# Reading 64 modulation slots of 1 MB as 32 pairs of 2 MB, into the same four buffers

**Trace summary.** The page is one execution under the profiler, slowest core; times in us unless marked ns, Lnnn a source line. Parts: engine busy times, 40 slices in busy tenths (PEclk is TensorE's granted clock), DMA queues, the critical chain, the costliest instruction groups (busy, mean ns, idle before and its releaser), DMA issues.

```text
span 946.7 us, 8598 instructions; the slowest of 8 cores (933.9 to 946.7 us)
## 1 busy us (share of the span) xinstructions
PE 702.2 (74%) x2954; PEld 333.7 (35%) x2954; DVE 355.6 (38%) x493; ACT 110.5 (12%) x205; POOL 47.8 (5%) x90
## 2 busy tenths in 40 slices
PE   1372989599589986998995966465767687767676
PEld 1331434247256553586432322121222222222121
DVE  0776776777974668644202003040300000000002
ACT  5500000230101122132012100000000011000001
POOL 2034000000100001000000000000000000000000
PEclk9685999897669988899997998889699999999999
DMA  8999999999999999999999999999999999999993
GB/s 263 319 313 321 331 336 340 335 328 330 312 342 337 336 314 337 337 332 330 329 338 338 340 329 340 339 333 336 341 337 335 339 340 337 336 335 337 341 326 107
DMA packets 43648, 308.31 MB, mean 326 GB/s; under 512 B 4883, under 2 KB 5267, under 8 KB 7059
## 3 DMA queue, kind: packets, MB, share of 16 engines
q1 hardware_dynamic: 36964, 264.67, 83.2%
q0 software_dynamic: 6048, 41.95, 13.7%
q10 hardware_dynamic: 594, 1.14, 0.5%
HBM read 307.21 MB, written 0.52 MB: 325 GB/s over the span
## 4 chain that ended last, share of the span: by engine, by line
DMA 42%; PE 23%; SPq 20%; DVE 9%; issue 4%; ACT 2%; DVEq 0%; POOL 0%; POOLq 0%; ACTq 0%
SPq L413 18%; DMA araw<-w_ada 13%; DMA raw<-w_split 11%; DMA raw<-w_proj 9%; DMA extra<-w_split 7%; PE ps L1191 5%; DVE acc L758 4%; PE ps L1420 3%; PE ps L1429 3%; PE ps L1225 3%; PE ps L1206 2%; DVE acc L771 2%; PE ps L1246 2%; SPq L386 2%; DMA xn<-x 1%
## 5 line engine op out<-in xcount | busy, mean ns | idle before, releaser
L771 DVE SCALAR_TENSOR_TENSOR acc<-araw,csil,acc 128x2048 f32<-128x2048 f32 x52 | 122.2, 2349 | 61.7 <-DMA araw<-w_ada 59.4
L1420 PE MATMUL ps<-extra,cat 128*64 128x512 f32 x352 | 92.0, 649 | 46.4 <-DMA extra<-w_split 43.9
L1067 DVE TENSOR_TENSOR hid<-sil,ps 128x256 f32<-128x256 f32 x11 | 4.6, 421 | 269.6 <-PE ps L1477 269.6
L1163 PE MATMUL ps<-hp,raw 128*128 128x512 f32 x192 | 90.4, 627 | 17.2 <-DVE hp L820 17.2
L758 DVE SCALAR_TENSOR_TENSOR acc<-araw,csil,acc 128x512 f32<-128x512 f32 (+1 forms) x90 | 84.8, 942 | 27.6 <-DMA araw<-w_ada 19.7
L1420 PE MATMUL ps<-raw,cat 128*64 128x512 f32 x184 | 53.1, 707 | 32.0 <-DMA raw<-w_split 32.0
L1420 PEld LDWEIGHTS ps<-extra,cat 128*64 128x64 f32 x352 | 26.8, 145 | 103.1 <-issue 102.5
L1163 PEld LDWEIGHTS ps<-hp,raw 128*128 128x128 f32 x192 | 37.8, 202 | 65.2 <-issue 65.2
L1225 PE MATMUL ps<-raw,hw 128*64 128x256 f32 x256 | 41.3, 482 | 20.5 <-DMA raw<-w_proj 20.5
L1420 PE MATMUL ps<-araw,cat 128*64 128x512 f32 x168 | 40.2, 602 | 18.4 <-DMA araw<-w_split 18.4
L1429 PE MATMUL ps<-extra,hid 128*64 128x512 f32 x160 | 38.7, 601 | 14.2 <-DMA extra<-w_split 14.2
(11 more groups left out here) (282 smaller groups left out, 763.7 us busy)
## 6 DMA issues: line engine op xcount, KB each, us to landing
araw<-w_ada SPq DMA_DIRECT2D x88, 1024.0 KB, 13.8
extra<-w_split SPq DMA_DIRECT2D x75, 1024.0 KB, 33.4
araw<-w_split SPq DMA_DIRECT2D x38, 1024.0 KB, 34.3
raw<-w_proj POOLq DMA_DIRECT2D x34, 1024.0 KB, 17.4
raw<-w_split SPq DMA_DIRECT2D x34, 1024.0 KB, 33.6
raw<-w_proj POOLq DMA_DIRECT2D x8, 768.0 KB, 12.1
raw<-w_ada SPq DMA_DIRECT2D x6, 1024.0 KB, 34.0
xn<-x SPq DMA_DIRECT2D x4, 1024.0 KB, 13.9
```

Of the source, the lines that this page charges most:

```text
L771: V.scalar_tensor_tensor(out=dst[:], in0=src[:], scalar=csil[:, k:k + 1], in1=dst[:], op0=ALU.mult, op1=ALU.add).then_inc(ada_acc, 1)
L1163: last = pe.matmul(ps[f][:], w[:, k, f * P:(f + 1) * P], hT[:, kt, :], start=(kt == 0), stop=(kt == KT - 1))
L1420: last = pe.matmul(bk[c:c + OWN, 0:CH], stat, wbuf[BUF[NPROJ + z]][:, k * CH:(k + 1) * CH], start=(first and k < 2), stop=(last_ and k >= ...
```

**Starting point.**

| | before |
|---|---|
| median of 3 runs | 951.3 us |
| profiled execution, its own time | 948.26 us |
| profiled execution, span of the slowest core | 946.7 us |
| TensorE matmul busy | 702.2 us (74%) |
| VectorE busy | 355.6 us (38%) |
| mean DMA rate, one core | 326 GB/s |
| bytes moved, one core | 308.31 MB |
| DMA packets, one core | 43648 |
| `araw<-w_ada` loads: count, median from issue to landing | 88, 13.8 us |

**Task.**

```python
mod = silu(c) @ w_ada + b_ada            # w_ada is 2048 x 12288 f32, 100 MB
sh1, sc1, gt1, sh2, sc2, gt2 = split(mod, 6)
h = rmsnorm(x, g_norm1) * (1.0 + sc1) + sh1
x = x + gt1 * hybrid_mixer(h, positions, w_in, b_gates, w_conv, ..., w_out)
h = rmsnorm(x, g_norm2) * (1.0 + sc2) + sh2
x = x + gt2 * swiglu(h, w_gate, w_up, w_down)
return rmsnorm(x, g_final)
```

**Patch.** The first 64 slots are laid out in memory as 32 pairs, with both slots of a pair behind each other in each partition. The buffers `araw` become halves of two buffers `atwo` of 16 KB per partition. One transfer of 2 MB fills such a buffer. It is issued when both slots that the buffer held are used up, and it counts on the semaphore of the pair's first slot; VectorE waits on that semaphore for either slot. VectorE's arithmetic, the bytes and the order of the slots stay as they were, and slots from 64 on are still loaded one at a time.

```diff
+TWOS = ADA_END[1]                                     # 64
+LEADER = [n - n % 2 if n < TWOS else n for n in range(N_ADA)]
...
-        araw = [sb(f"araw{i}", [P, SLOT]) for i in range(ADAS)]
+        atwo = [sb(f"atwo{i}", [P, 2 * SLOT]) for i in range(ADAS // 2)]
+        araw = [atwo[i // 2][:, i % 2 * SLOT:(i % 2 + 1) * SLOT] for i in range(ADAS)]
...
-                    sp.dma_start(dst[:], a["w_ada"][row]).then_inc(done, 16)
+                    sp.dma_start(dst[:], a["w_ada"][row - TWOS]).then_inc(done, 16)
...
-            for n in range(EARLY_ADA):
+            for n in range(0, TWOS, 2):
+                if n >= ADAS:
+                    sp.wait_ge(ada_acc, n - ADAS + 2)
+                sp.dma_start(atwo[n % ADAS // 2][:], a["w_twos"][n // 2]).then_inc(ada_ld[ABUF[n]], 16)
+            for n in range(TWOS, EARLY_ADA):
                 for i in MIX_AHEAD.get(n, ()):
                     mix_load(i)
                 if n >= ADAS:
                     sp.wait_ge(ada_acc, n - ADAS + 1)
                 ada_load(n)
...
-                    dve.wait_ge(ada_ld[ABUF[n]], 16 * ABUF[:n + 1].count(ABUF[n]))
+                    m = LEADER[n]
+                    dve.wait_ge(ada_ld[ABUF[m]], 16 * sum(ABUF[i] == ABUF[m] for i in sorted(set(LEADER[:m + 1]))))
...
+    w_twos = w_ada_s[:TWOS].reshape(TWOS // 2, 2, P, SLOT).transpose(0, 2, 1, 3).reshape(TWOS // 2, P, 2 * SLOT)
+    w_ada_s = w_ada_s[TWOS:]
```

More of the change, by code:

```diff
@@ L1614 @@
     cst[:, C_BG:C_BG + GATES] = np.asarray(b_gates, f).reshape(1, GATES)
-    shared = {"x": np.ascontiguousarray(x), "w_proj": w_proj, "w_split": w_split, "w_ada": w_ada_s, "w_gates": w_gates,
+    shared = {"x": np.ascontiguousarray(x), "w_proj": w_proj, "w_split": w_split, "w_ada": np.ascontiguousarray(w_ada_s), "w_twos": np.ascontiguousarray(w_twos), "w_gates": w_gates,
               "b_gate": np.ascontiguousarray(b_ada.reshape(6, D)[ADA[2:]]), "g_final": np.asarray(g_final, f)[None]}
```

**Effect.** The kernel now needs 2.6% more time.

| | before | after |
|---|---|---|
| median | 951.34 us (950.61 to 952.48) | 973.48 us (971.15 to 984.19) |
| profiled execution, its own time | 948.26 us | 971.15 us |
| span of its slowest core | 946.7 us | 969.4 us |
| bytes moved, one core | 308.31 MB | 308.30 MB |
| mean DMA rate, one core | 326 GB/s | 318 GB/s |

The changed kernel takes 1.0257 times as long, with a 95% interval of 1.0217 to 1.0297, which is about 24 us; the two medians are 22.1 us apart. The forecast was 958.5 us, and the range ended at 970. Here and in the experiments medians and spreads are of all executions of a kernel, ratios only of those in which neither half of the chip was clearly behind the other at a lower granted clock.

A forecast was written before the change was run, and what follows sets the result against it. The prediction took the kernel to be bound by its transfers. It added about 14 us lost in slots 0 to 31, nothing for slots 32 to 63, and took half back: +7 us, 958.5 us, range 949 to 970 us.

The forecast's parts named there:

- 14 us lost while slots 0 to 31 are read: Slots 0 to 31, 24.6 to 150.6 us: the 16 pairs may lose 0.9 us each, about 14 us.
- Bound by transfers, so that idle DMA time early is missing at the end: Whole kernel: DMA engines always busy early and much later, 331 and 337 GB/s; early idle time is missing at the end.
- Depth is what is lost: Slots 0 to 63: before, three buffers load while one is used up; now only one other pair loads.
- pieces of 16 KB per partition bring little: Loads of slots 0 to 63: half the issues, which cost nothing here, and longer packets; little expected from either.
- The pace of a pair in slots 0 to 31: Slots 0 to 31: (11.0 landing + 6.6 VectorE) / 2 = 8.8 us a pair, against 7.9 us before.
- There is slack and I count nothing: Slots 32 to 63, 150.6 to 298.1 us: at 9.2 us a pair before, there is slack, so no loss counted.
- Part of the 14 us comes back; I take half: Projection queue and other cores use bandwidth these loads leave free; half of the 14 us returns, leaving +7 us.
- The way to a faster kernel: Transfers of 16 KB per partition 2% faster over 67 MB, projection loads filling gaps: about 947 us; chance of faster 0.14.

**Why the forecast had the direction and missed the size.**

**The cause.** The change costs time because four buffers that were refilled one by one are now refilled as two pairs, so that the DMA engines are in part idle while VectorE works (a share of 0.85 to 0.87 from 25 to 150 us, where it was 0.99 to 1.00), in a kernel whose time is its bytes. With 1 MB transfers kept and only the waits put on pairs, the kernel took 1.0215 times as long as before, while the changed kernel on the same chip took 1.0236; 960.35 and 961.22 us. Two delays make it up, and each costs time alone: issuing both slots of a pair only when both buffers are used up costs 9.7 us (a ratio of 1.014), and starting on a pair only when both slots have landed 9.2 us (1.0122). Both at once cost 19.0 us (1.0211).

**The forecast as a sum.** It was 951.3 us, plus 14 us lost while slots 0 to 31 are read, plus nothing for slots 32 to 63, minus half of the 14 us that would come back: 958.5 us, where 973.48 us was measured. On the mean of the eight cores, the first 32 slots lost 17.5 us, the next 32 another 10.1 us, and 3.8 us came back by the end: 23.8 us in span, where the sum had 7. So the larger part of what was missed, 10.1 of some 17 us, is the term that was put at nothing.

**Bound by transfers, so that idle DMA time early is missing at the end: right.** The changed kernel read 9.5 MB less by 300 us, worth 28 us at 337 GB/s, and it ended 22.7 us later in span. From 500 to 700 us the rate was 337 GB/s in both kernels.

**Depth is what is lost (how much is in flight at once), and pieces of 16 KB per partition bring little: right.** With the same waits, the kernels with merged and with separate transfers end 0.9 us apart. The Trainium skill, on the page "DMA: Bandwidth & Descriptors", section "Rules for kernel authors", asks for at least 1 MiB per DMA for full bandwidth; the transfers before were already of that size, and the trace shows them at 331 to 337 GB/s with a DMA share of 1.00. The Trainium skill, on the page "HBM Reference", section "Specifications (TRN2)", puts a core's share of the memory at about 358 GB/s when both cores of a pair stream. The late stretches of all these kernels show 337 to 342 GB/s, somewhat below it. That the cores meet this limit, so that longer pieces could not help, is possible, but no run here tested it.

**The pace of a pair in slots 0 to 31: right, in part by luck.** With two buffers, a pair was to take half of the time for it to land and for VectorE to use it up. The forecast was 8.8 us, from a landing of 11.0 us and 6.6 us of VectorE. Measured: from 27.5 to 169.1 us for 16 pairs, 8.85 us a pair, where it was 7.9 us. Its two terms were off in opposite directions: the 15 pairs issued from 34 to 157 us took 12.2 us to land in the median (8.3 to 14.8), and VectorE mostly needed 5.45 us instead of 6.6 for each pair that it takes in parts of 1024 columns, which is half of them. And to these 15 us come 3.5 us at the start, since VectorE could not begin until the whole first pair was there. The first 32 slots lost 18.5 us, not 14.

**"There is slack and I count nothing" for slots 32 to 63: wrong, and the larger miss.** At 8.8 us a pair the transfers were to keep up with slots that took 9.2 us a pair before. These 9.2 us a pair were an average of two parts with different limits. The second one, slots 48 to 63, took 11.0 us a pair, since VectorE puts other work of its own between them (3.8 us of the convolution of the keys after each of slots 50 to 57). The first one, slots 32 to 47, took 7.4 us a pair and was as short of bytes as the slots ahead. Pairs made it 9.0 us and lost 13.0 us; slots 48 to 63 then won back 3.2 us (11.9 and 1.8 us on the mean of the eight cores). With pairs for slots 0 to 31 alone the kernel took 1.014 times as long, and its slots 32 to 63 took 147.8 us, as before (147.5 us). With the waits on pairs for all 64 slots, on the same chip, they took 156.6 us and the kernel 6.8 us more.

The formula of the forecast, half the sum of landing and use, would have given 7.85 us for a pair of slots 32 to 47, from (11.0 + 4.7) / 2, and so only 3.5 us of loss. It takes VectorE's time for a pair as two multiplications of 2.35 us. In the trace other work falls between the two slots of a pair and holds both buffers. VectorE's timeline of the changed kernel, where it computes angles between slots 38 and 39, the two of one pair:

```profile
195.48 2.35 DVE L780 SCALAR_TENSOR_TENSOR acc<-atwo,csil,acc 128x2048 f32<-128x2048 f32 x1 [2.71 <-DMA atwo<-w_twos]
197.75 0.32 DVE L801 CAST ang<-angk 128x320 f32<-128x320 int32 x1
...
204.00 0.33 DVE L809 TENSOR_SCALAR ang<-ang 128x320 f32<-128x320 f32 x1
204.24 7.26 DVE L780 SCALAR_TENSOR_TENSOR acc<-atwo,csil,acc 128x2048 f32<-128x2048 f32 x3
216.31 2.35 DVE L780 SCALAR_TENSOR_TENSOR acc<-atwo,csil,acc 128x2048 f32<-128x2048 f32 x1 [4.81 <-DMA atwo<-w_twos]
```

And its DMA share and rate (the last two columns; TensorE's busy time is the second) in the same stretch:

```profile
200.00:204.00 4.00, 1.01 (x9) 0.10 (x8) 3.15 (x9) 0.00 (x0) 0.53 (x1) 1.00 0.54 174
204.00:208.00 4.00, 0.09 (x1) 0.12 (x1) 3.88 (x3) 3.50 (x6) 0.00 (x0) 0.66 0.24 100
```

The angles take 6.6 us. Meanwhile the one pair in flight finishes and no buffer is free to ask for more: the rate falls to 100 GB/s. TensorE stands still too, for 6.9 us until 207.9, so the projection queue frees no buffer either. But in the kernel before it stood still there as well, for 8.8 us until 187.5; the angles ran from 177.4 to 184.0 us, and the DMA engines stayed busy, at 332 and 338 GB/s:

```profile
180.00:184.00 4.00, 0.00 (x0) 0.00 (x0) 3.27 (x9) 0.00 (x0) 0.00 (x0) 0.83 0.97 332
184.00:188.00 4.00, 0.47 (x3) 0.50 (x3) 3.89 (x2) 3.87 (x7) 0.00 (x0) 0.50 1.02 338
```

**"Part of the 14 us comes back; I take half": wrong in its reason, near in its size.** The forecast let the projection queue and the other cores use what these loads leave free. All eight cores fell short together, at 279 to 289 GB/s up to 150 us, and nothing came back before slot 48. The projection queue has four buffers that TensorE frees, and TensorE was itself waiting for the late modulation: its wait for the first scaled part of `h` grew from 11.3 to 13.6 us, and in the first 330 us the queue issued 25 loads instead of 28. What came back came later: 1.8 us in slots 48 to 63 and 3.8 us between slot 64 and the end, on the mean of the eight cores. That is a fifth of the 29.4 us lost by slot 48, and not half. With pairs for slots 0 to 31 alone, where the forecast would have been +7 us, the kernel took 12.2 us longer. Where the 3.8 us come from was not tested.

**The way to a faster kernel**, merged transfers 2% faster and gaps filled by the projection loads, did not happen: the kernel with merged transfers was not faster than the one with separate ones and the same waits (961.22 and 960.35 us), and the gaps stayed.

**What to carry to other kernels.**

When transfers are merged over a fixed set of buffers, count what is still in flight at the worst moment, which is the longest other work of the engine that frees them, and not only the mean pace. Merging two slots puts off both the refill of the first buffer and the first use of what has landed; here each of the two alone cost 1.2 to 1.4%. A slack worked out over a stretch is to be split where the engine's other work starts or ends, since a part without slack hides in the average.

**What the runs showed of the hardware.**

Two adjacent rows of 8 KB per partition, read as 16 KB, are counted as one packet: the change took away 4609 packets of 43648. Of these 4096 are 64 slots x 128 partitions halved, and 512 are packets under 512 B (4883 fell to 4371), 16 for each of the 32 transfers saved. With 11% fewer packets and twice the length for a fifth of the bytes, the kernel ran within 0.9 us of the one with 8 KB pieces and the same waits.

How the two delays combine is not settled. The times say that they add up (9.7 + 9.2 against 19.0 us, each uncertain by 4 to 6 us by its interval), the ratios that they do a little less (1.4 and 1.2% against 2.1%), and the profiles that they do more: on the mean of the eight cores slot 64 starts 8.7 us behind with only the issue of the loads put on pairs, 10.0 us with only VectorE's start put on pairs, and 27.9 us with both. These are single profiled executions, set against one of the kernel before on another chip. Both delays lengthen the same round trip of a buffer; what that makes of their sum was argued, not tested.
